# Light steps take the PSUM banks that the wide stage of the moment leaves free, least recently used first

## The diff under test

In `place` the ring of banks for light steps now depends on the wide stage that the list is in: 6, 7, 2, 3, 4, 5 in up stages and 6, 7, 0, 1 in the others (ahead of the first glu tile all eight, as before). A light step takes the bank of the ring that light steps used the longest time ago; a score step (`sc`, and `snw`, `ssc` of the sample) takes the pair used the longest time ago. Uses by wide tiles are not in `used`. The functions that wrote 6 + a for a pair now write b + a. Order and content of the steps are unchanged.

```diff
-        out, freed, turn = [], {(2 + k) % 8: ("b_out" if k < 4 else "c_out", k) for k in range(8)}, 0
+        out, used, stage, freed = [], {}, "", {(2 + k) % 8: ("b_out" if k < 4 else "c_out", k) for k in range(8)}
         main = P.index(("glu", 0, 0))
         for i, s in enumerate(P):
             k, args = s[0], s[1:]
             banks = []
+            if k in heavy:
+                stage = k
             if k in light:
-                ring = [6, 7] if i > main else [6, 7, 0, 1, 2, 3, 4, 5]
-                banks = [6, 7] if k in ("sc", "snw", "ssc") else [ring[turn % len(ring)]]
-                turn += 1
+                if i < main:
+                    ring = [6, 7, 0, 1, 2, 3, 4, 5]
+                else:
+                    ring = [6, 7, 2, 3, 4, 5] if stage == "up" else [6, 7, 0, 1]
+                if k in ("sc", "snw", "ssc"):
+                    first = min(ring[::2], key=lambda b: max(used.get(b, -1), used.get(b + 1, -1)))
+                    banks = [first, first + 1]
+                else:
+                    banks = [min(ring, key=lambda b: used.get(b, -1))]
                 sig = (light[k], args)
+                for b in banks:
+                    used[b] = i
...
-            ins = e.matmul(m.banks[6 + a][:, 0:512], lhsT=m.KT[half, p, (B + kb - 1) % 8, :], rhs=m.QT[B % 2][half, p * 4:(p + 1) * 4, :].rearrange("p l k -> p (l k)"),
+            ins = e.matmul(m.banks[b + a][:, 0:512], lhsT=m.KT[half, p, (B + kb - 1) % 8, :], rhs=m.QT[B % 2][half, p * 4:(p + 1) * 4, :].rearrange("p l k -> p (l k)"),
...
-            e.tensor_tensor(out=m.scf[a][:], in0=m.banks[6 + a][:, 0:512], in1=m.bias[:, kb, 4 * h:4 * h + 4, :].rearrange("p l k -> p (l k)"), op=ALU.add).then_inc(*S["s_biased"].up((B, p, kb, a)))
+            e.tensor_tensor(out=m.scf[a][:], in0=m.banks[b + a][:, 0:512], in1=m.bias[:, kb, 4 * h:4 * h + 4, :].rearrange("p l k -> p (l k)"), op=ALU.add).then_inc(*S["s_biased"].up((B, p, kb, a)))
```

More of the change, by code:

```diff
@@ L2395, in pe_snw @@
             half = slice(a * 64, (a + 1) * 64)
-            ins = e.matmul(m.banks[6 + a][0:64, 0:256], lhsT=m.KTn[half, hp, :], rhs=m.QTs2[half, hp, :], start=True, stop=True)
+            ins = e.matmul(m.banks[b + a][0:64, 0:256], lhsT=m.KTn[half, hp, :], rhs=m.QTs2[half, hp, :], start=True, stop=True)
         ins.then_inc(*S["snw_made"].up(hp))
@@ L2405, in dve_snw @@
         for a in range(2):
-            e.tensor_tensor(out=m.scfn[:, a * 256:(a + 1) * 256], in0=m.banks[6 + a][0:64, 0:256], in1=m.sbn[:, 2 * hp + a, :], op=ALU.add).then_inc(*S["snw_biased"].up((hp,)))
+            e.tensor_tensor(out=m.scfn[:, a * 256:(a + 1) * 256], in0=m.banks[b + a][0:64, 0:256], in1=m.sbn[:, 2 * hp + a, :], op=ALU.add).then_inc(*S["snw_biased"].up((hp,)))
     def act_snw(self, e, w, hp, b, before):
@@ L2462, in pe_ssc @@
                 c = (2 * i + hk // 2) * 16
-                ins = e.matmul(m.banks[6 + hk % 2][:, c:c + 16], lhsT=m.KTc[p % 2][half, i, hk // 2, :], rhs=m.QTs2[half, hk // 2, s * 16:(s + 1) * 16], start=True, stop=True)
+                ins = e.matmul(m.banks[b + hk % 2][:, c:c + 16], lhsT=m.KTc[p % 2][half, i, hk // 2, :], rhs=m.QTs2[half, hk // 2, s * 16:(s + 1) * 16], start=True, stop=True)
         ins.then_inc(*S["ssc_made"].up(p))
@@ L2474, in dve_ssc @@
             v4 = lambda x: x.rearrange("p b (k a c) -> p b k a c", k=2, a=2)[:, :, :, a, :]
-            e.tensor_tensor(out=v4(m.sscf[p % 2][:]), in0=m.banks[6 + a][:, 0:64].rearrange("p (b k c) -> p b k c", b=2, k=2), in1=v4(ins_b(m.sbc[:], 1, 2)), op=ALU.add).then_inc(*S["ssc_biased"].up((p,)))
+            e.tensor_tensor(out=v4(m.sscf[p % 2][:]), in0=m.banks[b + a][:, 0:64].rearrange("p (b k c) -> p b k c", b=2, k=2), in1=v4(ins_b(m.sbc[:], 1, 2)), op=ALU.add).then_inc(*S["ssc_biased"].up((p,)))
     def act_ssc(self, e, w, p, b, before):
```

## What the kernel has to compute

```python
hn = rmsnorm(x, norm_mix[layer])
# layer 0: S5 scan of 64 groups, gelu, then
z = gelu(y) @ w_glu; y = z_in * sigmoid(z_gate)
# layer 1:
q = rmsnorm((hn @ w_q).reshape(..., 16, 64), q_norm)
s = einsum('...qhgd,...khd->...hgqk', qg, k) * HEAD_DIM ** -0.5 - slopes * dist
p = softmax(concat([s, sink]))[..., :-1]
y = einsum('...hgqk,...khd->...qhgd', p, v) @ w_o
# both layers:
x = x + y
x = x + square(relu(rmsnorm(x, norm_ffn[layer]) @ w_up)) @ w_down
# between them: shared K/V = rmsnorm(x, kv_norm) @ w_kv, K normed per head
```

## Baseline

| | before |
|---|---|
| time, median of 2 runs | 3244.44 us (3244.26 to 3244.63) |
| the profiled execution: its time, its span | 3244.08 us, 3242.5 us |
| TensorE busy | 2814.6 us (87%) |
| VectorE, ScalarE, GpSimd busy | 1223.7, 1098.3, 1006.2 us |
| chain that ended last: TensorE, DMA, VectorE | 73%, 10%, 5% |
| spans of the 8 cores | 3190.8 to 3242.5 us |
| granted clock of TensorE, mean | 0.950 to 0.958 |

### Its profile

The page is one execution under the profiler, slowest core; times in us unless marked ns, Lnnn a source line. Parts: engine busy times, 40 slices in busy tenths (PEclk is TensorE's granted clock), DMA queues, the critical chain, the costliest instruction groups (busy, mean ns, idle before and its releaser), DMA issues.

```text
span 3242.5 us, 48424 instructions; the slowest of 8 cores (3190.8 to 3242.5 us)
## 1 busy us (share of the span) xinstructions
PE 2814.6 (87%) x16467; PEld 1425.4 (44%) x16771; DVE 1223.7 (38%) x2184; ACT 1098.3 (34%) x2041; POOL 1006.2 (31%) x1144
## 2 busy tenths in 40 slices
PE   2575699778999799999998899999999999977899
PEld 2474345434444445444443344444444444433454
DVE  3775145423242434310134444444444343432301
ACT  3433432332324232313143542525252535323120
POOL 2343363535435262615130221303040404023040
PEclk9787799999999899999999999999999999998899
DMA  9999477869677696745542435444454545452243
GB/s 136 168 144 184 126 236 200 219 180 235 184 214 211 194 257 195 224 145 204 184 180 96 155 124 175 144 147 175 135 196 137 180 145 169 137 167 78 87 142 133
DMA packets 170603, 546.68 MB, mean 169 GB/s; under 512 B 25244, under 2 KB 93116, under 8 KB 127804
## 3 DMA queue, kind: packets, MB, share of 16 engines
q1 hardware_dynamic: 114476, 498.21, 47.2%
q0 software_dynamic: 51152, 45.09, 11.4%
q10 hardware_dynamic: 4736, 0.26, 0.2%
HBM read 539.26 MB, written 96.14 MB: 196 GB/s over the span
## 4 chain that ended last, share of the span: by engine, by line
PE 73%; DMA 10%; DVE 5%; issue 4%; ACT 3%; POOL 2%; SPq 2%; DVEq 0%; ACTq 0%; POOLq 0%
PE bank L1312 25%; PE bank L1302 23%; PE bank L1322 5%; PE bank L1333 5%; PE bank L1343 3%; DMA xst<-xp 3%; DMA W<-wup 3%; DMA trb<-sTr 2%; PE bank L1371 1%; PE bank L1293 1%; PE bank L1383 1%; PE bank L2237 1%; PE bank L1241 1%; PE bank L1203 1%; ACT HN L1469 1%
## 5 line engine op out<-in xcount | busy, mean ns | idle before, releaser
L1302 PE MATMUL bank<-XT,W 128*128 128x512 bf16 x3972 | 943.8, 388 | 53.5 <-DMA W<-wup 19.4
L1312 PE MATMUL bank<-W,Hh 128*128 128x512 bf16 x3978 | 932.9, 384 | 9.0 <-DVE HNt L1740 1.7
L1925 POOL TENSOR_TENSOR Hh<-Hh 128x512 bf16<-128x512 bf16 x512 | 551.1, 1079 | 813.0 <-ACT Hh L1540 809.2
L1302 PEld LDWEIGHTS bank<-XT,W 128*128 128x128 bf16 x4096 | 393.0, 100 | 503.6 <-issue 99.8
L1312 PEld LDWEIGHTS bank<-W,Hh 128*128 128x128 bf16 x4096 | 390.5, 99 | 452.9 <-issue 38.8
L1540 ACT ACTIVATE Hh<-bank 128x512 bf16<-128x512 f32 x512 | 305.6, 597 | 729.8 <-PE bank L1302 728.2
L1795 DVE TENSOR_TENSOR scf<-bank,bias 128x512 f32<-128x512 f32 x248 | 160.4, 685 | 324.7 <-PE bank L1371 319.7
L1322 PE MATMUL bank<-W,XTg 128*128 128x512 bf16 x1002 | 227.9, 386 | 25.8 <-DVE HNt L1740 21.0
L1599 ACT ACTIVATE exb<-scf 128x512 bf16<-128x512 f32 x248 | 151.7, 626 | 260.0 <-DVE scf L1795 170.5
L1842 POOL TENSOR_SCALAR rstd<-ssq 128x4 f32<-128x4 f32 x24 | 5.5, 228 | 624.4 <-ACT HNt L1525 623.6
L1322 PEld LDWEIGHTS bank<-W,XTg 128*128 128x128 bf16 x1024 | 100.7, 99 | 150.2 <-issue 35.5
(11 more groups left out here) (366 smaller groups left out, 3031.7 us busy)
## 6 DMA issues: line engine op xcount, KB each, us to landing
W<-wup SPq DMA_DIRECT2D x128, 1024.0 KB, 6.6
W<-wdn SPq DMA_DIRECT2D x128, 1024.0 KB, 4.9
W<-wglu SPq DMA_DIRECT2D x32, 1024.0 KB, 7.5
W<-wkvq SPq DMA_DIRECT2D x27, 1024.0 KB, 5.0
wyb<-sWy SPq DMA_DIRECT2D x48, 384.0 KB, 8.8
wup<-w_up POOLq DMA_DIRECT2D x16, 1024.0 KB, 20.9
wdn<-w_down POOLq DMA_DIRECT2D x16, 1024.0 KB, 26.1
R<-xp SPq DMA_DIRECT2D x8, 2048.0 KB, 17.6
```

What stands on the lines that cost most here:

```text
L1302: ins = e.matmul(m.banks[b][:, 0:512], lhsT=W[:, kt, (ft % 4) * 128:(ft % 4 + 1) * 128], rhs=m.XT[:, kt, :], start=(kt == 0), stop=(kt == 7))
L1312: ins = e.matmul(m.banks[b][:, 0:512], lhsT=m.Hh[:, ft, r * 128:(r + 1) * 128], rhs=W[:, f, :], start=(ft == 0), stop=(ft == 31))
L1925: e.tensor_tensor(out=m.Hh[:, ft, :], in0=m.Hh[:, ft, :], in1=m.Hh[:, ft, :], op=ALU.mult).then_inc(*S["squared"].up((l, u, ft)))
```

## On the chip

Change in run time: -2.6%.

| | before | after |
|---|---|---|
| time, median | 3246.1 us (10 runs) | 3162.44 us (12 runs) |
| ratio of after to before, 95% interval | | 0.9739 (0.9716 to 0.9762) |
| the profiled execution: its time, its span | 3244.08, 3242.5 us | 3162.83, 3161.2 us |
| spans of the 8 cores | 3190.8 to 3242.5 us | 3128.2 to 3161.2 us |
| chain that ended last: TensorE, DMA, VectorE | 73%, 10%, 5% | 75%, 10%, 4% |

Medians and the ratio differ a little because the ratio leaves disturbed runs out. The kernel is faster by 2.6%, where 1.3% was forecast. On a second chip the same two kernels gave 0.9768 (0.9739 to 0.9797).

The account below looks back on a forecast made before the run. TensorE, running its steps in fixed order, was taken to set the attention layer's time, with light steps' bank waits holding back wide matmuls. 3244 - 41 - 5 + 4 = 3202 us, range 3172 to 3236 us.

Parts of the forecast that it names:

- The six waits that were counted: Attention layer: six kinds of TensorE bank waits by light steps, together 48.0 us; 0.85 of them, 41 us, were to go.
- the data a light step needs is older than the bank it waits for: Attention layer: the reason given why nearly all the 48.0 us of bank waits should go with four to six banks.
- and 5 us for smaller bank waits of the same kind: Smaller bank waits of light steps, the few in the first layer included: 5 us less.
- The prediction moved idle time alone: Whole kernel: the change acts on bank waits alone; no matmul, copy or transfer is added or taken away.
- The waits given back: Stage borders: a wide tile may wait for a bank a light step holds, about once in each of 30; 4 us added.
- mostly hidden behind tiles of eight matmuls of 388 ns: Stage borders: waits for a held bank would be mostly hidden behind the wide tiles before, each eight matmuls of 388 ns.
- The rival with a wait of some 2 us at each of 30 borders: Stage borders: wide tiles wait a queue of VectorE evictions, nothing gained elsewhere; about 3262 us, no chance of its own.
- Layer 0: forecast near zero: First layer: its few bank waits were included in the 5 us for smaller waits, with no term of their own.
- 0.16 for more than 2%: Whole kernel: chance of 0.16 for faster by over 2%, beside 0.80 for within 2% and 0.04 for slower.

## Review

### Why the prediction was wrong

The direction and the mechanism were right; the size was not. 3202 us was forecast (3172 to 3236, "within 2%" at 0.80), and 3162 us was measured, 2.6% faster. Below, the attention part is the stretch from the first matmul of the last down stage of layer 0 to the last matmul; a light step is one of the small steps (transposes, S5 steps, scores, values) that the plan puts between wide matmul tiles; "that core" is the one on which both traces were read row by row.

**The main cause, as forecast.** Light steps no longer wait for a bank that an eviction still empties. Giving the wider choice of banks to the attention part alone took the kernel to 0.9751 of the time before (the full change: 0.9768 on the same chip); giving it to the set-up and layer 0 alone, 0.9965. In the trace the attention part lasts 1553 us before and 1487 us after (median of six cores): 66 us. The wider choice in the attention part alone made it 74 us shorter; parting score steps from the other light steps, on a fixed pair of banks and with no rotation at all, 60 us. On one core the stretch gave 68 us, and its terms can be read off.

**The six waits that were counted: right.** The prediction summed six kinds of waits of light steps for banks 6 and 7 in the attention layer (value steps and transposes behind scores, scores behind transposes and outputs) to 48 us and took 0.85 of them, 41 us. On that core they were 49.5 us, and 47.1 went. The step that the data a light step needs is older than the bank it waits for held: waits for data and weights behind the freed banks grew by 6 us.

**The step that failed: "and 5 us for smaller bank waits of the same kind".** The trace of before listed fifteen more rows of them in the attention part, of 0.4 to 3.1 us each (3.1 us where value steps waited for the eviction of transposed keys, 2.4 where the sample's key transposes waited for scores, and so on). All went: 21.7 us, not 5.

**A term that was missing: busy time.** The prediction moved idle time alone. TensorE's busy time in the attention part fell by 14 us as well (1433.1 to 1418.8), with the same matmuls. Where two waits of 1.25 and 1.61 us came close together, the granted clock stood at 0.54 just behind them and the next eight wide matmuls took 3.29 us; without the waits they took 1.89 us. The two speeds are the chip's 1.2 and 2.4 GHz. 27 fewer wide matmuls of that core ran at the lower one (82 after, 109 before), and at 0.21 us each, the difference between starts 427 and 216 ns apart, that is about 6 us. The Trainium skill, "TensorE: Matmul & The Clock Gate", section "Wait — 56ns, not 53.3ns?", has starts of such matmuls 426.7 ns apart at the lower level and 215.7 ns at the higher; by that page each would save an estimated 0.21 us, and the trace, with 427 and 216 ns, agrees. The other 8 us are, by an estimate, idle time under another name. A record of a wide matmul lasts 379 ns while the next one starts after 216, so the record ahead of a wait covers some 0.16 us of it; the listed waits of TensorE in this stretch fell from 87 to 37, and 50 times 0.16 us is 8 us.

**The waits given back: 4 us forecast, more measured.** The prediction gave 4 us to wide tiles that wait at stage borders for a bank a light step still holds. Such waits came, but longer: in the attention part 8.7 us behind value steps, up to 3.2 us at once, and in layer 0 some 14 us on that core in five waits of up to 5.2 us. The choice goes by what light steps used last and does not ask whose bank comes next. With some 6 us of longer waits for data and for weights, the attention part gave back about 15 us. So its sum is 47 + 22 + 14 - 15 = 68 us against the 42 us that were forecast for the whole kernel. The prediction took these waits to be mostly hidden behind tiles of eight matmuls of 388 ns; but a tile takes 1.89 us, for its matmuls start 216 ns apart. The rival with a wait of some 2 us at each of 30 borders, priced at 3262 us, is 60 us on top of 3202 and so still counts the gain; "nothing gained" would have been 3304. Neither came: the border waits of the whole kernel are some 22 us on that core.

**Layer 0: forecast near zero, and nearly so.** On that core 14.6 us of S5 output steps that waited for VectorE's evictions went, with some 3 us of smaller ones, and 14 us at borders came. Waits for weights were longer too (8.7 to 18.5 us), but with the old banks in layer 0 they were 17.3 us on the same core in another execution, so this is not shown to come from the change. With the change there alone the kernel gained 11 us (0.9965, 0.9936 to 0.9994), an interval that reaches almost to none.

**The chances.** 0.16 for more than 2% was too low: the listed bank waits alone came to 71 us in the attention part of that core, 2.2%. They could have been added up from the trace of before. Part of the first comparison may be luck: in the two profiled executions the slowest core went from 25 us above the median core to 10, which is 15 us on top of what the median core gained. On the second chip, with 0.9768, the slowest core stood about 15 us above the median core both before and after, and the median core itself gained 77 us (3236 to 3159 us on average).

### What to carry to other kernels

On an engine that runs its steps in order, add up every wait that is for a buffer and not for data, the small rows too, and expect them all to go when the kinds of step with slow evictions get buffers of their own; here two more banks, fixed, shortened the attention part by 60 us, and full rotation there by 74. Where freed buffers belong to the wide stage before or after, look at the first tile behind each border: it can inherit a slow eviction (up to 5.2 us here), which in layer 0 took back most of what was freed. Count a little more than the listed waits too, as the record ahead of each hides part of it.

### What the runs showed of the hardware

Right behind two short waits, of 1.25 and 1.61 us with a score step between them, the granted clock of a stretch was 0.54, and without the waits it stayed at 1.00 in the same work. It does not follow every such pair: behind waits of 0.72 and 1.61 us, 35 us earlier on the same core, the wide tile took its usual 1.89 us. Short waits can thus cost more than their sum: here 109 slow wide matmuls before and 82 after, for the same work. The advice of the Trainium skill, "Perfetto Trace Analysis", section "Matmuls", that independent groups should rotate through different PSUM banks so that evictions overlap the next group, is borne out: score steps on banks apart from the others' shortened the attention part by 60 us, and rotation within a kind by 14 more where no border waits ate it up.
